# Routing of a mixture of experts: rows turned between the choosing steps, ranks from three products with running sums

## What was changed

The turning of block 0's rows is issued between the logits' product and the turning of the logits; blocks 1 to 3 keep their place. ScalarE copies block 0's rows ahead of its first exponential, those of blocks 1 and 2 ahead of the second, and those of block 3 behind it. VectorE forms running sums of `e2` over the four blocks in a new tile, one copy and three additions, each waiting for the one before. The ranks are one product of `e2` with the triangular constant over 128 columns, plus one of the running sums with ones over 96 columns; the counts are one product of the last running sum with ones. Before, these were ten and four products of 32 columns.

```diff
--- before.py
+++ after.py
@@ -1362,7 +1362,7 @@
         sb = lambda name, shape, dt=F32: st.enter_context(k.nc.sbuf_tensor(name, shape, dt)).ap()
         self.xg = sb("xg", [128, 4, D])
         self.lg, self.oh = sb("lg", [128, 4, 36]), sb("roh", [128, 2, 4, 32])
-        self.ee, self.e2 = sb("ree", [128, 4, 32]), sb("re2", [128, 4, 32])
+        self.ee, self.e2, self.pre = sb("ree", [128, 4, 32]), sb("re2", [128, 4, 32]), sb("rpre", [128, 4, 32])
         self.g4, self.s = sb("rg4", [128, 3, 16]), sb("rs", [128, 16, 8])
         self.nb, self.io = sb("rnb", [128, 3, 32]), sb("rio", [128, 64])
         self.gate, self.dst = sb("gate", [128, 2, 4]), sb("dst", [128, 2, 4], U32)
@@ -1375,6 +1375,7 @@
         self.rank, self.pick = sig.pe("rank"), sig.pe("pick")
         self.lg_out, self.gexp, self.vexp, self.row = (sig.act(n) for n in ("lgT", "gexp", "vexp", "row"))
         self.biased, self.gdiff, self.vdiff, self.both = (sig.dve(n) for n in ("biased", "gdiff", "vdiff", "both"))
+        self.summed = sig.dve("rsummed")
         self.step, self.ranked, self.placed = sig.dve("step"), sig.dve("ranked"), sig.dve("placed")
         self.gated, self.dest, self.indexed, self.blocks = (sig.dve(n) for n in ("gated", "dest", "indexed", "blocks"))
         self.rows = [sig.pdma(f"rows{i}") for i in range(4)]
@@ -1389,27 +1390,22 @@
             ins = k.mm(k.ps[0:36, b, :], k.wr[:, m, :], k.uT[:, m, NM:L], m == 0, m == 7)
         ins.then_inc(self.logits.next(), 1)
         k.give((b, b + 1), self.lg_out.at(1))
+        self.row_pe(0)
         P.wait_ge(*self.lg_out.at(1))
         self.bank["lturn"] = b = k.pair()
         for i in range(4):
             ins = k.tr(k.ps[:, b, 36 * i:36 * i + 36], self.lgT[:, 128 * i:128 * i + 128])
         ins.then_inc(self.lturn.next(), 1)
         k.give((b, b + 1), self.biased.at(1))
-        for i in range(4):
-            self.bank["row", i] = b = k.pair()
-            for x in range(8):
-                ins = k.tr(k.ps[:, b + x // 4, 128 * (x % 4):128 * (x % 4) + 128],
-                           k.uT[:, x, NM + 128 * i:NM + 128 * i + 128])
-            ins.then_inc(self.rturn.next(), 1)
-            k.give((b, b + 1), self.row.at(2 * i + 2))
+        for i in range(1, 4):
+            self.row_pe(i)
         P.wait_ge(*self.both.at(1))
         self.bank["rank"] = b = k.pair()
-        for i in range(4):
-            for j in range(i):
-                k.mm(k.ps[:, b, 32 * i:32 * i + 32], k.ones, self.e2[:, j, :], j == 0, False)
-            k.mm(k.ps[:, b, 32 * i:32 * i + 32], k.con["u"], self.e2[:, i, :], i == 0, True)
-        for j in range(4):
-            ins = k.mm(k.ps[:, b + 1, 0:32], k.ones, self.e2[:, j, :], j == 0, j == 3)
+        flat = lambda x: x.rearrange("p a e -> p (a e)")
+        k.mm(k.ps[:, b, 0:128], k.con["u"], flat(self.e2), True, False)
+        P.wait_ge(*self.summed.at(4))
+        k.mm(k.ps[:, b, 32:128], k.ones, flat(self.pre[:, 0:3, :]), False, True)
+        ins = k.mm(k.ps[:, b + 1, 0:32], k.ones, self.pre[:, 3, :], True, True)
         ins.then_inc(self.rank.next(), 1)
         k.give((b, b + 1), self.ranked.at(1))
         P.wait_ge(*self.placed.at(1))
@@ -1419,22 +1415,36 @@
         ins.then_inc(self.pick.next(), 1)
         k.give((b, b + 1), self.indexed.at(1))
 
+    def row_pe(self, i):
+        k = self.k
+        self.bank["row", i] = b = k.pair()
+        for x in range(8):
+            ins = k.tr(k.ps[:, b + x // 4, 128 * (x % 4):128 * (x % 4) + 128],
+                       k.uT[:, x, NM + 128 * i:NM + 128 * i + 128])
+        ins.then_inc(self.rturn.next(), 1)
+        k.give((b, b + 1), self.row.at(2 * i + 2))
+
+    def row_act(self, i):
+        A, ps, b = self.k.A, self.k.ps, self.bank["row", i]
+        A.wait_ge(*self.rturn.at(i + 1))
+        A.copy(self.xg[:, i, 0:512], ps[:, b, :]).then_inc(self.row.next(), 1)
+        A.copy(self.xg[:, i, 512:1024], ps[:, b + 1, :]).then_inc(self.row.next(), 1)
+
     def act(self):
         k, A = self.k, self.k.A
         self.norm.root_act()
         A.wait_ge(*self.logits.at(1))
         A.copy(self.lgT, k.ps[0:36, self.bank["logits"], :]).then_inc(self.lg_out.next(), 1)
+        self.row_act(0)
         gd = self.g4[:, 2, :]
         A.wait_ge(*self.gdiff.at(1))
         A.activation(gd, gd, ACT.Exp).then_inc(self.gexp.next(), 1)
+        self.row_act(1)
+        self.row_act(2)
         v2 = self.s[:, 5, 0:4]
         A.wait_ge(*self.vdiff.at(1))
         A.activation(v2, v2, ACT.Exp).then_inc(self.vexp.next(), 1)
-        for i in range(4):
-            b = self.bank["row", i]
-            A.wait_ge(*self.rturn.at(i + 1))
-            A.copy(self.xg[:, i, 0:512], k.ps[:, b, :]).then_inc(self.row.next(), 1)
-            A.copy(self.xg[:, i, 512:1024], k.ps[:, b + 1, :]).then_inc(self.row.next(), 1)
+        self.row_act(3)
 
     def pool(self):
         k, G = self.k, self.k.G
@@ -1511,6 +1521,11 @@
         V.tensor_tensor(self.gate[:, 1, :], v2, self.gate[:, 0, :], MUL).then_inc(self.gated.next(), 1)
         V.wait_ge(*s.last())
         V.tensor_tensor(e2, oh[:, 0], oh[:, 1], ADD).then_inc(self.both.next(), 1)
+        V.wait_ge(*self.both.at(1))
+        V.tensor_copy(self.pre[:, 0, :], e2[:, 0, :]).then_inc(self.summed.next(), 1)
+        for i in range(1, 4):
+            V.wait_ge(*self.summed.last())
+            V.tensor_tensor(self.pre[:, i, :], self.pre[:, i - 1, :], e2[:, i, :], ADD).then_inc(self.summed.next(), 1)
 
     def place_dve(self):
         k, V, s = self.k, self.k.V, self.step
```

## What the kernel has to compute

```python
def hierarchical_moe(v2d, w_rg, b_rg, w_re, b_re, w_e_in, w_e_out):
    g_logits = vf @ w_rg.astype(jnp.float32) + b_rg.astype(jnp.float32)
    g_idx = jnp.argmax(g_logits, axis=-1)
    p_g = jnp.take_along_axis(g_prob, g_idx[:, None], axis=1)[:, 0]
    e_logits = (vf @ w_re.astype(jnp.float32) + b_re.astype(jnp.float32)).reshape(T, N_GROUPS, EXPERTS_PER_GROUP)
    e_sel = jnp.take_along_axis(e_logits, g_idx[:, None, None], axis=1)[:, 0]
    top_v, top_i = lax.top_k(e_sel, TOP_K)
    gate = jax.nn.softmax(top_v, axis=-1) * p_g[:, None]
    expert_id = (g_idx[:, None] * EXPERTS_PER_GROUP + top_i).astype(jnp.int32)
    ...
    order = jnp.argsort(eid)
    counts = jnp.bincount(eid, length=N_EXPERTS).astype(jnp.int32)
    starts = jnp.cumsum(counts) - counts
    ...
    dest = pstarts[se] + jnp.arange(A, dtype=jnp.int32) - starts[se]
    ...
    def run(args):
        tok_b, e = args
        xb = v_pad[tok_b]
        hu = xb @ w_e_in[e]
        a, u = jnp.split(hu, 2, axis=-1)
        return (jax.nn.silu(a) * u) @ w_e_out[e]
```

## Baseline

| | |
|---|---|
| time, median of 3 runs | 3104.16 us (3103.21 to 3108.31) |
| profiled execution | 3106.01 us, span 3104.5 us |
| TensorE busy | 2716.1 us, 87% of the span |
| VectorE busy | 1093.5 us, 35% |
| ScalarE busy | 896.2 us, 29% |
| GpSimd busy | 169.1 us, 5% |
| mean granted TensorE clock | 0.95 of full speed |
| DMA | 404.96 MB, mean 130 GB/s |

### Its profile

How to read it: one execution, slowest core, us unless ns; L and a number is a source line. 1 busy time by engine, 2 the same in 40 slices (tenths; PEclk the granted TensorE clock), 3 DMA queues, 4 the chain that set the end, 5 groups by cost and what they waited for, 6 DMA issues and landing times. The chain is left out here.

```text
span 3104.5 us, 37450 instructions
## 1 busy us (share of the span) xinstructions
PE 2716.1 (87%) x15848; PEld 2069.9 (67%) x15848; DVE 1093.5 (35%) x1982; ACT 896.2 (29%) x1302; POOL 169.1 (5%) x227
## 2 busy tenths in 40 slices
PE   7989999898777767659999979898989898799997
PEld 6768888675322222259999969587878775487785
DVE  4346666433111111142333243243434334333333
ACT  4235554322000000032221241334434322322222
POOL 0000000000100000010000000030212110000000
PEclk9999999998898999979999989998989899899998
DMA  3032211225899999832222222111111112222221
GB/s 126 21 113 62 63 59 53 94 89 205 323 397 394 401 395 402 349 114 89 89 87 89 63 78 82 57 52 39 51 45 52 38 65 93 68 95 95 88 90 53
DMA packets 86598, 404.96 MB, mean 130 GB/s; under 512 B 10504, under 2 KB 10888, under 8 KB 61216
## 3 DMA queue, kind: packets, MB, share of 16 engines
q1 hardware_dynamic: 71856, 357.14, 31.9%
q0 software_dynamic: 7728, 31.74, 2.9%
q10 hardware_dynamic: 6848, 13.67, 1.2%
HBM read 379.29 MB, written 23.20 MB: 130 GB/s over the span
## 5 line engine op out<-in xcount | busy, mean ns | idle before, releaser
L198 PE MATMUL ps<-uTr,ringr 128*128 128x512 f32 (+1 forms) x1408 | 416.0, 341 | 0.0
L198 PE MATMUL ps<-muh,ringr 128*128 128x264 f32 (+1 forms) x1504 | 385.1, 347 | 25.5 <-DVE uTr L446 17.4
L198 PE MATMUL ps<-buh,ringr 128*128 128x512 f32 (+1 forms) x1312 | 355.8, 357 | 20.4 <-DVE ringr L411 15.5
L411 DVE TENSOR_TENSOR ringr<-ring,ringr 128x1024 fp32r<-128x1024 f32 (+1 forms) x215 | 257.6, 1210 | 259.7 <-ACT ringr L405 259.4
L198 PE MATMUL ps<-fuh,ringr 128*128 128x264 f32 (+1 forms) x1296 | 283.2, 325 | 18.4 <-DVE ful L446 18.3
L198 PEld LDWEIGHTS ps<-muh,ringr 128*128 128x128 f32 x1504 | 249.9, 196 | 54.7 <-issue 24.9
L405 ACT CAST ringr<-ring 128x1024 fp32r<-128x1024 f32 (+1 forms) x215 | 219.1, 1036 | 164.1 <-DMA ring<-in_w_fi 37.4
L198 PEld LDWEIGHTS ps<-uTr,ringr 128*128 128x128 f32 x1408 | 247.8, 195 | 26.6 <-issue 6.0
L198 PEld LDWEIGHTS ps<-buh,ringr 128*128 128x128 f32 x1312 | 222.4, 192 | 54.7 <-issue 27.0
L198 PE MATMUL ps<-rmore,exT 128*64 128x512 f32 x736 | 188.7, 642 | 72.1 <-DMA rmore<-in_w_ein 70.2
L198 PEld LDWEIGHTS ps<-fuh,ringr 128*128 128x128 f32 x1296 | 204.0, 191 | 41.5 <-issue 18.6
(11 more groups left out here) (426 smaller groups left out, 4266.1 us busy)
## 6 DMA issues: line engine op xcount, KB each, us to landing
rmore<-in_w_ein SPq DMA_DIRECT2D x92, 1024.0 KB, 30.4
rmore<-in_w_eout SPq DMA_DIRECT2D x48, 1024.0 KB, 30.2
ring<-in_w_ein SPq DMA_DIRECT2D x36, 1024.0 KB, 30.7
ring<-in_w_fi SPq DMA_DIRECT2D x54, 512.0 KB, 3.8
fmore<-in_w_fi SPq DMA_DIRECT2D x34, 512.0 KB, 3.8
ring<-in_w_hg SPq DMA_DIRECT2D x32, 512.0 KB, 3.9
ring<-in_w_eout SPq DMA_DIRECT2D x16, 1024.0 KB, 31.4
ring<-in_w_out SPq DMA_DIRECT2D x32, 512.0 KB, 3.9
```

What stands on the lines that cost most here:

```text
L198: return self.P.matmul(out, lhsT, rhs, start=start, stop=stop, skip_group_check=True)
L411: self.k.V.tensor_tensor(low, self.part(i), high.bitcast(F32), SUB).then_inc(self.rest.next(), 1)
```

## Timing with the edit

The kernel needs nearly the same time, 0.19% less.

The changed kernel takes 3098.25 us (median of 20 runs, 3093.32 to 3100.1) against 3103.64 us (20 runs, 3100.64 to 3108.31) for the one before. The ratio is 0.9981 with a 95% interval of 0.9974 to 0.9988: 3.7 to 8.1 us less. The prediction said 3100.3 us.

A forecast was written before the change was run, and what follows sets the result against it. The prediction took the experts' stage as DMA-bound behind one routing chain. Saving 5.1 us from choice to counts, less about 0.2 and 1 us given back, gave 3104.2 - 3.9 = 3100.3 us, range 3096.5 to 3104.5.

The forecast's parts named there:

- What sets the end: Experts' stage behind routing: runs at the DMA rate, 398 GB/s, so the change is worth what it takes off DMA's standstill.
- Choice to counts: Routing, from the choice complete to VectorE reading the counts: 7.27 us before, put at 2.2 us, a saving of 5.1.
- Block 0's turning ahead of the logits' turning: Routing, ahead of the choice: turning block 0's rows there gives back about 0.2 us of the saving.
- The first gather in the loads' traffic: End of routing: indices come 4.9 us earlier, while weight loads still run; the gather shares DMA for 2 us, giving back 1 us.
- The sum: Whole kernel: DMA's standstill shrinks by about 4 us, passed on by the DMA-bound stage; 3104.2 - 3.9 = 3100.3 us.
- some 5 us: Routing chain: the most that it allows the change to gain, 0.17%.
- way to slower: Earlier gathers and row stores wait in the loads' traffic, no standstill won: 3106 us; slower by over 0.2% given 0.04.

## Afterwards

### Why the prediction was right

The main cause of the 5.4 us (3.7 to 8.1) is that the time between the choice of experts and the reading of their counts fell from 7.55 to 2.33 us, on a chain at whose end the weight loads go on again. While routing runs, these loads fill all 14 slots; then they stand still until the first expert's products free one. That happens 3.6 us earlier after the routing's first row than in the kernel before (46.9 us after it instead of 50.5), and the stretch from the first scaled row of the routing to the last expert's output shrank from 563.9 to 559.2 us. With 22 more products on that chain (9.6 us) the changed kernel took 3106.13 us; with the same products beside the chain, while VectorE worked, 3098.98 us, as fast as without them. So TensorE's work in itself, off the chain, has no measurable price here. The 3.6 us are traced; the rest, up to the 5.4 of the medians, is not.

Point by point:

- **What sets the end.** The prediction said that the change is worth what it takes off DMA's standstill, as the experts' stage runs at the DMA rate. That held: 9.6 us of passes added on the chain came out as 7.3 us at the first refill of a slot and 6.4 us at the end of the experts. (Between 9.6 and 7.3: 0.7 us of the passes fell into a wait, the first gather found DMA idle and took 1.0 us less, and the logits' product happened to be 0.7 us shorter in that trace.)
- **Choice to counts.** Predicted: 5.1 us less, from the turning of block 3 taken off this path (1.4 us) and from three products in place of fourteen. Measured: 5.22. The turning's part of it was 1.0 us rather than 1.4, by the kernel in which the rows alone were moved (7.55 to 6.56 us): in the kernel before, the first small products already began 1.0 us after the choice was complete. The running sums, which had to be finished before the second product, held TensorE up by 0.35 us.
- **Block 0's turning ahead of the logits' turning.** Predicted to give back 0.2 us, measured 0.35: the copy of the logits to their bias step took 1.39 us where it was 1.11, as TensorE was still turning rows, and 0.06 us lie between the later steps.
- **The first gather in the loads' traffic.** Predicted to give back 1 us. From the indices to the first turned rows it took 6.49 us instead of 5.41: 1.08.
- **The sum.** Predicted 3.9 us for the whole. The first refill of a slot comes 3.6 us earlier after the routing's first row (46.9 against 50.5 us); the 0.3 us under the forecast are mostly the 0.35 in place of 0.2 above, 1.08 in place of 1, and 0.2 us more between the first turned rows and the refill, against 0.1 us more won at the counts. The last expert's output comes 4.7 us earlier. The 1.1 us between them arise in the 512 us from that refill to the last output, which vary by as much among kernels with the same experts' code (511.4 to 513.4 us in the six traces); no run explains them, nor the further 0.7 us to the medians. The time thus came out better than the chain accounts for, and that part is not to the credit of the sum. The median of all runs fell by 5.4 us, above the "some 5 us" that the prediction called the most; the interval reaches down to 3.7, so the runs don't contradict that bound, nor do they show it.
- **What the prediction passed over.** It priced the moved turning and copies only by block 3's turning. They have a second effect that the sum needed and did not name: the row stores, 8 to 17 us under way amid the loads, start earlier. Before, the last one was issued at 766.46 us and took 16.5 us, to about 783.0, 1.7 us ahead of the indices, which were complete at 784.7. With the three products but the old place of the rows, the first gather started 4.2 us after the indices, 3.0 us more than in the changed kernel, as it waited for the last store; the first refill came only 1.5 us earlier than in the kernel before (3.6 with both parts), and the time, 3103.85 us, was not measurably below before. The prediction's way to slower ("row stores wait in the loads' traffic") comes near this effect; moving the copies kept it out: in the changed kernel the last store was issued at 760.99 and took 13.9 us, to about 774.9, 2.1 us ahead of the indices.

The last store of the changed kernel, by the view of its line in the window of that store:

```profile
DMA to landing us min/median/max: 13.9/13.9/13.9
```

So a further cut of the rank chain alone would run into that store after about 2 us. It would also send the first gather into more of the loads' traffic, which gave all back where it was seen: with indices 0.7 us earlier the gather took 6.0 us to land instead of 5.2, and the first rows were turned no sooner. A kernel with a larger cut was not tried.

### What to carry to other kernels

In a serial stretch ahead of a DMA-bound one, count the passes between two VectorE steps. Here fourteen products of 32 columns cost 6.2 us where three wider ones cost 1.6, and the price is nearly per product, whatever its width: each pass has a weight load of its own, and at a granted clock of 0.50 six passes of 128, 96 and 32 columns took 1.47 us, 0.25 each, against 0.22 for one of 32 columns. Before shortening one branch of a chain, look up when the other inputs of its end arrive (landing times of DMA, not lengths of the issuing rows): the faster branch is worth only the gap between them. Work that an idle engine did beside the chain, 9.6 us of it, cost no measurable time here.

### What the runs showed of the hardware

A pass of 32 moving columns cost as much as its weight load. The 44 passes of the 22 added products (128x32, with 128x128 weights) took 9.57 us, 0.22 us each, at a granted clock of 0.50 (1.2 GHz), and their 44 weight loads 9.51 us. Of the run with the products beside the chain:

```profile
760.19 9.51 PEld L198 LDWEIGHTS ps<-re,o 128*128 128x128 f32 x44
```

The six passes behind the 44 added ones, in the run with them on the chain, span 769.43 to 770.90:

```profile
769.43 0.78 PE L198 MATMUL ps<-re,con 128*128 128x128 f32 x2
770.00 0.90 PE L198 MATMUL ps<-rpre,o 128*128 128x96 f32 x4
```

The view of stretches of the run with the products beside the chain (window, its length, busy us and instructions of PE, PEld, DVE, ACT and POOL, then granted clock, DMA share, GB/s) shows that clock:

```profile
763.00:774.00 11.00, 8.34 (x47) 8.21 (x47) 8.55 (x43) 0.00 (x0) 0.00 (x0) 0.50 1.01 423
```

The Trainium skill, in "TensorE: Matmul & The Clock Gate", section "LDWEIGHTS (loading the stationary operand)", has the load go by the weights' columns alone, about P/1.2 ns for P of them: an estimate of 107 ns for 128 columns. The trace of the changed kernel agrees at full clock (1.00 from 753.4 to 756 us), in the loads of the row turning, 2.60 us for 24, 0.108 each:

```profile
753.40 2.60 PEld L202 LDWEIGHTS ps<-con,uT 128*128 128x128 f32 x24
```

At 0.50 of the clock a load of this size took twice that, 0.216 us (9.51 for 44). That columns alone count is not borne out by every row: when the first gathered rows are turned, also at 0.50, the weights are 64 rows by 128 columns, and eight loads took 0.93 us, 0.12 each.

```profile
783.25 0.93 PEld L202 LDWEIGHTS ps<-con,xg 64*128 64x128 f32 x8 [6.65 <-issue]
```

The clock stayed at 0.50 while those 44 passes ran. In the changed kernel, where the first expert's products begin at 785.16 us, it was still 0.50 in the 2 us from 786 and 0.90 in the next two:

```profile
786.00:788.00 2.00, 2.00 (x8) 0.79 (x6) 0.00 (x0) 0.00 (x0) 0.06 (x1) 0.50 0.47 129
788.00:790.00 2.00, 2.00 (x10) 0.64 (x9) 0.00 (x0) 0.00 (x0) 0.00 (x0) 0.90 0.22 35
```
